# Running sums of a depthwise convolution: SBUF or a PSUM bank

## What was changed

The two running sums of a tile, `y[:, p, :]` and `yodd`, become two runs of 128 columns in PSUM bank 7. The last tap (k = 30) reads its sum from PSUM and writes `y` in SBUF, and the closing addition reads the odd sum from PSUM. The second spread of scales before it, which used bank 7, goes to bank 6. Order, waits and shapes of the operations stay.

```diff
--- before.py
+++ after.py
@@ -184,7 +184,6 @@
         spread = sb("spread", [P, KW])
         hq = sb("hq", [P, D])
         y = sb("y", [P, 4, NQ])
-        yodd = sb("yodd", [P, NQ])
         ysq = sb("ysq", [P, 4, NQ])
         rstd = sb("rstd", [P, NQ])
 
@@ -272,7 +271,8 @@
 
 
         STAT_BANK = {"ffn1": 4, "proj": 6}
-        SCALE_BANK = {"ffn1": (5, 6), "proj": (7, 7)}
+        SCALE_BANK = {"ffn1": (5, 6), "proj": (7, 6)}
+        TAP_BANK = 7
 
         def gain_in(d):
 
@@ -953,18 +953,18 @@
                         between[p, k]()
                     src = g[:, k:k + WINDOW - 1:STRIDE]
                     w = consts[:, C_CW + p * TAPS + k:C_CW + p * TAPS + k + 1]
-                    if k == 0:
-                        nc.vector.tensor_scalar(y[:, p, :], src, w, consts[:, C_CB + p:C_CB + p + 1], ALU.mult, ALU.add).then_inc(tap_done, 1)
-                    elif k == 1:
+                    total = ps[:, TAP_BANK, (k % 2) * NQ:(k % 2 + 1) * NQ]
+                    if k < 2:
                         if p:
                             dve.wait_ge(tap_done, base)
-                        nc.vector.tensor_scalar(yodd[:, :], src, w, None, ALU.mult).then_inc(tap_done, 1)
+                        nc.vector.tensor_scalar(total, src, w, consts[:, C_CB + p:C_CB + p + 1] if k == 0 else None,
+                                                ALU.mult, *((ALU.add,) if k == 0 else ())).then_inc(tap_done, 1)
                     else:
-                        total = yodd[:, :] if k % 2 else y[:, p, :]
                         dve.wait_ge(tap_done, base + k - 1)
-                        nc.vector.scalar_tensor_tensor(out=total, in0=src, scalar=w, in1=total, op0=ALU.mult, op1=ALU.add).then_inc(tap_done, 1)
+                        nc.vector.scalar_tensor_tensor(out=y[:, p, :] if k == TAPS - 1 else total, in0=src, scalar=w, in1=total,
+                                                       op0=ALU.mult, op1=ALU.add).then_inc(tap_done, 1)
                 dve.wait_ge(tap_done, base + TAPS)
-                nc.vector.tensor_tensor(y[:, p, :], y[:, p, :], yodd[:, :], ALU.add).then_inc(tap_done, 1)
+                nc.vector.tensor_tensor(y[:, p, :], y[:, p, :], ps[:, TAP_BANK, NQ:2 * NQ], ALU.add).then_inc(tap_done, 1)
 
 
             def k_columns(j):
```

## What the kernel has to compute

```python
h = h + 0.5 * _swiglu(_rms(h, ffn1_norm), ffn1_w_gate, ffn1_w_up, ffn1_w_down)
u = _rms(h, mix_norm) @ w_in                       # q, k, v, ca, cg
...
glu = ca * jax.nn.sigmoid(cg)
y = conv_b + sum(conv_w[k] * glu[t - 30 + k] for k in range(31))   # causal, one filter for each channel
conv = silu(layernorm(y, conv_ln_g, conv_ln_b))
h = h + concatenate([attn, conv]) @ w_out
h = h + 0.5 * _swiglu(_rms(h, ffn2_norm), ffn2_w_gate, ffn2_w_up, ffn2_w_down)
```

## The kernel as it stood

| | |
|---|---|
| Timed runs | 815.42, 818.88, 843.96 us |
| Profiled execution, slowest core (2) | span 821.9 us; cores 808.7 to 821.9 us |
| Busy: TensorE, VectorE, ScalarE, GpSimd | 94%, 58%, 36%, 25% |
| Chain that ended last, whole span | taps L965: 3% (odd sum) and 2% (even sum) |
| Taps L965, even sum, x60 | 288 / 343 / 2433 ns (shortest, median, longest) |
| Taps L965, odd sum, x56 | 337 / 344 / 2489 ns |
| TensorE in 590 to 605 us | busy 11.42 us, granted clock 0.71 |
| Granted clock of TensorE in 560 to 575 us | 0.94 |

### Profiler output for the unedited kernel

The page is one execution under the profiler, slowest core; times in us unless marked ns, Lnnn a source line. Parts: engine busy times, 40 slices in busy tenths (PEclk is TensorE's granted clock), DMA queues, the critical chain, the costliest instruction groups (busy, mean ns, idle before and its releaser), DMA issues.

```text
span 821.9 us, 11149 instructions; the slowest of 8 cores (808.7 to 821.9 us)
## 1 busy us (share of the span) xinstructions
PE 775.2 (94%) x4512; PEld 736.2 (90%) x4512; DVE 480.5 (58%) x730; ACT 298.7 (36%) x444; POOL 208.0 (25%) x120
## 2 busy tenths in 40 slices
PE   4999999999999999999999999988489999999997
PEld 4999999999999999999999999887489888777775
DVE  5774443626354434536353524899953546699994
ACT  6742113122212113122222124743223537776671
POOL 1210000010100000010001026576522003388771
PEclk9999999999999999999999999999678888899999
DMA  8344221312212311313212203132411104999980
GB/s 251 113 120 127 79 76 52 103 52 65 90 53 59 89 60 52 103 52 84 71 52 82 73 3 124 55 112 72 150 52 45 50 1 147 308 262 327 326 293 26
DMA packets 26418, 88.52 MB, mean 108 GB/s; under 512 B 2944, under 2 KB 5248, under 8 KB 26368
## 3 DMA queue, kind: packets, MB, share of 16 engines
q1 hardware_dynamic: 26224, 87.46, 34.6%
q10 hardware_dynamic: 144, 0.36, 0.1%
HBM read 87.28 MB, written 0.52 MB: 107 GB/s over the span
## 4 chain that ended last, share of the span: by engine, by line
PE 72%; DVE 18%; ACT 4%; issue 3%; DMA 1%; POOL 1%; SPq 1%; ACTq 0%; DVEq 0%; POOLq 0%
PE ps L1120 24%; PE ps L1122 23%; PE ps L1121 23%; DVE wl L789 4%; DVE yodd L965 3%; DVE y L965 2%; DVE kl L789 2%; DVE xl L801 2%; DVE xl L789 2%; DMA h<-in_xT 1%; PE ps L1275 1%; PE ps L1364 1%; POOL tmp L462 1%; DVE h L848 1%; ACT xh L491 1%
## 5 line engine op out<-in xcount | busy, mean ns | idle before, releaser
L1120 PE MATMUL ps<-xh,wh 128*128 128x352 f32 (+1 forms) x832 | 271.7, 327 | 25.2 <-DVE spread L937 13.5
L1121 PE MATMUL ps<-xl,wh 128*128 128x352 f32 (+1 forms) x832 | 270.0, 325 | 0.0
L1122 PE MATMUL ps<-xh,wl 128*128 128x352 f32 (+1 forms) x832 | 269.8, 324 | 0.0
L1120 PEld LDWEIGHTS ps<-xh,wh 128*128 128x128 f32 x832 | 160.4, 193 | 26.1 <-POOL wl L440 15.3
L1121 PEld LDWEIGHTS ps<-xl,wh 128*128 128x128 f32 x832 | 160.4, 193 | 0.0
L1122 PEld LDWEIGHTS ps<-xh,wl 128*128 128x128 f32 x832 | 160.3, 193 | 0.0
L491 ACT ACTIVATE wh<-wraw 128x1024 fp32r<-128x1024 f32 x110 | 111.2, 1047 | 122.7 <-PE ps L1122 111.0
L449 POOL TENSOR_TENSOR tmp<-tmp,along 128x352 f32<-128x352 f32 x44 | 41.6, 945 | 429.1 <-ACT tmp L561 429.1
L440 POOL TENSOR_TENSOR wl<-wraw,wh 128x1024 fp32r<-128x1024 f32 x36 | 97.4, 2720 | 76.7 <-ACT wh L491 76.7
L1120 PE MATMUL ps<-kh,wh 128*128 128x352 f32 x352 | 113.9, 324 | 0.1
L1122 PE MATMUL ps<-kh,wl 128*128 128x352 f32 x352 | 113.2, 322 | 0.0
(11 more groups left out here) (201 smaller groups left out, 984.8 us busy)
## 6 DMA issues: line engine op xcount, KB each, us to landing
wraw<-in_stream SPq DMA_DIRECT2D x120, 512.0 KB, 5.0
h<-in_stream SPq DMA_DIRECT2D x31, 512.0 KB, 8.0
tmp<-in_stream SPq DMA_DIRECT2D x7, 512.0 KB, 6.1
h<-in_xT SPq DMA_DIRECT2D x8, 352.0 KB, 7.9
wraw<-in_stream SPq DMA_DIRECT2D x4, 256.0 KB, 6.8
out<-hq SPq DMA_DIRECT2D x2, 256.0 KB, 2.2
along<-in_table ACTq DMA_DIRECT2D x1, 352.0 KB, 2.8
consts<-in_smalls SPq DMA_DIRECT2D x1, 81.0 KB, 2.2
```

The lines of the kernel that those rows point to most:

```text
L1120: nc.tensor.matmul(o, lhs_hi, rhs_hi, start=start, stop=False)
L1121: nc.tensor.matmul(o, lhs_hi, rhs_lo, start=False, stop=False)
L1122: return nc.tensor.matmul(o, lhs_lo, rhs_hi, start=False, stop=stop)
```

## Measured

Faster: a run takes 3.0% less time than it did.

The changed kernel took 792.65 us (median of 4 runs, 790.24 to 793.34) against 817.15 us for the kernel before, measured again beside it. The ratio is 0.9702, with a 95% interval of 0.9673 to 0.9731. The medians lie 24.5 us apart.

A forecast was written before the change was run, and what follows sets the result against it. It took the kernel as TensorE-bound nearly everywhere, but not where the change acts. Waits of 13.5 and 3.6 us plus some 4 us of clock were summed to 21 us, less 1 for new small waits: 798 us, range 790 to 807.

The forecast's parts named there:

- The main cause: VectorE's convolution: with sums in PSUM, taps escape GpSimd's hold; 14 held operations cost some 25 us beyond 0.26 us each.
- TensorE's two waits would go: During VectorE's convolution: TensorE's waits for the last channel tile's gated columns, 13.5 us, and normalised queries, 3.6 us, disappear.
- the clock: TensorE's 11.4 us of work in 590 to 605 us, at clock 0.71, would take some 4 us less without the idle stretch.
- new small waits: Allowance of 1 us taken off the sum, as TensorE might meet new small waits once the old ones go.
- the lead would last: After the convolution VectorE is idle half the time, so the lead is kept; the second FFN's weights move with it.
- The feared way to slower: Sums written to PSUM return late: taps take 0.6 us, 116 cost 39 us, kernel 833 us; slower by over 2%: 0.05.

## Looking back

### Why the prediction was right, and which terms of its sum were off

The forecast was 798 us, 790 to 807 us, faster by some 20 us; the kernel took 792.65 us, 24.5 us less than the kernel before.

**The main cause** is that GpSimd no longer holds up VectorE's taps. In the kernel before, a tap reads the gated tile and the running sum, both from SBUF, and when GpSimd is splitting weights the next tap follows after 2.4 us in place of 0.26 us. With the sum in PSUM the longest tap took 0.366 us. What decides is the second input. With the results of the taps written to PSUM and the second input read from a tile of constants in SBUF the kernel took 817.75 us, the time of before (817.46 us beside it); with the second input read from PSUM and the results in SBUF it took 793.31 us. That GpSimd is the other party is shown by the kernel before with GpSimd's low parts of twelve weight units cut from 1024 to 64 columns: 795.25 us, a ratio of 0.9706, with the sums still in SBUF. The Trainium skill's page "SBUF — State Buffer", section "Who interferes with whom", says that a VectorE instruction with two SBUF inputs contends with a GpSimd instruction that reads SBUF, and that one with at most one, outside the modes that use both ports, doesn't. The trace agrees: beside GpSimd's operations the longest tap of the first kind took 2.5 us, and that of the second 0.346 us.

**That TensorE's two waits would go** (13.5 us for the fourth gated tile, 3.6 us for the normalised queries) was right; neither is in the trace after. It was also right to put both down to the taps: with the fourth tile alone made earlier, the kernel before took 818.5 us, and the wait on the queries grew to 20.4 us.

**The term that was mis-sized is the clock.** The forecast took 4 us for the work of 590 to 605 us, 11.4 us at a clock of 0.71, set against the clock from before the wait. That clock was 0.94, and 11.4 x (1 - 0.71 / 0.94) gives 2.8 us, not 4. The figures were also of core 2: on it and on core 3 the clock was 0.81 from 607 to 729 us as well, where the other cores had 1.00 nearly throughout. Core 0 shows what the waits cost. There the kernel before had these waits of TensorE (total, times, longest) and, around them, these stretches (length, busy time of TensorE, of its weight loads, VectorE, ScalarE and GpSimd, granted clock, DMA share, GB/s):

```profile
PE ps L1120 <- DVE spread L937: 13.8, 1, 13.8
PE ps L1292 <- DVE qtok L917: 3.6, 1, 3.6
PE ps L1120 <- POOL wl L440: 0.8, 1, 0.8
```

```profile
577.66:591.31 13.65, 4.41 (x15) 4.44 (x16) 13.62 (x24) 3.38 (x3) 8.21 (x4) 0.50 0.59 188
591.31:601.56 10.25, 6.68 (x45) 6.39 (x43) 10.18 (x30) 2.04 (x3) 3.50 (x1) 1.00 0.07 22
601.56:608.38 6.82, 6.82 (x26) 6.82 (x27) 5.00 (x15) 1.85 (x4) 0.00 (x0) 0.50 0.11 43
```

TensorE stood idle from 573.1 to 586.9 us and from 597.0 to 600.6 us, and twice the clock went down to 0.50, the lower of its two levels (1.2 in place of 2.4 GHz), with TensorE busy for 4.41 and 6.82 us of that. At 0.50 one matmul came every 0.26 to 0.29 us, at 1.00 every 0.15 us, so half of those 11.2 us is lost: 5.6 us. In the kernel after, the clock is 1.00 from 544.6 us to 785 us on this core, and all of it comes back. (A stretch at 0.50 near 537 to 544 us is in both kernels.) With the waits (13.8, 3.6, and 0.8 us for a low part of weights from GpSimd, which the forecast had left out) that is 23.8 us, and the stretch with the convolution got 24.1 us shorter: 23.3 us of lead at 591.0 us, and 0.8 us by which the changed kernel had stood behind. The 1 us that the forecast took off for new small waits didn't come. So the mechanism was right, and the clock was taken too small, one wait left out and an allowance made that wasn't needed. That the forecast came as near as it did is in part luck: its own figures for the clock give 19 us in all and not 20, and 20 off 818.88 us is 799 and not 798. The rest up to 24.5 us, the difference of the medians of the slowest core, has not been traced; the span of core 0 shrank by 23.2 us.

**That the lead would last** was right: on core 0 it is 23.3 us at 591.0 us and 23.3 us at 674.9 us, before the second FFN. The transfers of that FFN's weights moved with it: the DMA engines were busy for 0.96 of 680 to 700 us before, and for 0.94 of 657 to 677 us after.

**The feared way to slower**, a sum that comes back late from PSUM, isn't there. Sixteen taps that read and write PSUM took 4.23 us, 0.26 us each, as in SBUF. Only the two first taps of a tile, which have no second input, got longer: a median of 0.380 us against 0.344 and 0.282 us, eight in all.

### What to carry to other kernels

When operations of VectorE that are short by their size show a median of 0.3 us and a maximum of 2.4 us, lay GpSimd's timeline beside them before anything else; if each long one ends with a GpSimd operation and reads two tensors from SBUF, try one of its inputs in a free PSUM bank: here that gave the time back. It is the input that had to move; the result could lie in either memory. Look at which chain the held operations delay: here the wait showed at two places of TensorE with a single cause, and mending one of them alone gave nothing.

### What the runs showed of the hardware that was not expected

- The hold goes both ways, and dense small operations can be the holder. In the kernel before a 286-column operation of GpSimd (L462), 0.69 to 0.72 us otherwise, took 4.14 us when it began amid back-to-back taps, which went on at 0.26 us each: it began at 558.68 us, the last of those taps ended at 562.27 us and the operation at 562.82 us. In the changed kernel all four take 0.69 to 0.70 us. With GpSimd's parts cut to 64 columns it was GpSimd that waited:

```profile
564.97 0.34 POOL L441 TENSOR_TENSOR wl<-wraw,wh 128x64 fp32r<-128x64 f32 x1 [0.52 <-ACT wh L492]
567.50 4.66 POOL L441 TENSOR_TENSOR wl<-wraw,wh 128x64 fp32r<-128x64 f32 x4 [2.19 <-ACT wh L492]
```

  One part takes 0.34 us when free, and four took 4.66 us amid taps. Yet six long GpSimd operations in a row let one tap through after each. What decides who goes next when both engines have work queued was not tried.
- A first tap of a tile, which reads only one tensor, was held too when it went from SBUF to SBUF (2.13 and 2.42 us for the two of the first tile), and so is L914, 8 columns wide. In the kernel before it takes 2.08 us on every core; in the changed one 1.98 to 2.21 us on five cores, 0.58 us on two and 0.23 us on one, and on the first seven it ends 0.03 us after the GpSimd operation beside it, so its time is that of what was left of this operation. With its result in PSUM the first tap is not held (0.416 us at the longest). So for this kind of operation, unlike for the taps with two inputs, the place of the result may matter; of the eight first taps, those of the first tile (539.96 us) and of the fourth (569.38 us) ran beside GpSimd, each pair in 0.67 us.
